# First norm of a decoder step: two of eight squares and one addition on GpSimd

### What does this kernel compute?

```python
def rms_norm(x, g):
    y = x * lax.rsqrt(jnp.mean(x * x, axis=-1, keepdims=True) + RMS_EPS)
    return y * g
...
xn = rms_norm(x, norm_mix_g)
z = xn @ w_in        # q, k, v and the three inputs of the short convolution
...                  # windowed attention and convolution, output projection,
...                  # second norm, SwiGLU, final norm
```

### What does the change do?

GpSimd, after its tables and a memset, squares tiles 7 and 6 of the input and adds the two squares. ScalarE's squares end at tile 5. VectorE adds the squares of tiles 1 to 5 and then GpSimd's sum. The waits count accordingly.

```diff
+        sq_pool = [work[:, 0:TOK], early[:, 0, 1, :]]
...
                 if u in FIRST_KEYS_BEHIND:
                     sp.wait_ge(raw_lo, KT)
-                    sp.wait_ge(sq_done, KT)
+                    sp.wait_ge(sq_done, KT - 2)
+                    sp.wait_ge(made, 3)
...
             pool.memset(q_blk[:, :, :, :], 0.0).then_inc(q_zeroed, 1)
-
-            pool.wait_ge(sq_added, KT - 1)
+            for k, square in ((7, sq_pool[0]), (6, sq_pool[1])):
+                pool.wait_ge(x_in[k], 16)
+                chain(pool.tensor_tensor(square, res[:, k, :], res[:, k, :], ALU.mult))
+            pool.tensor_tensor(sq_pool[0], sq_pool[0], sq_pool[1], ALU.add).then_inc(made, 1)
+
+            pool.wait_ge(sq_added, KT - 2)
             straight(2)
...
-                    pe.wait_ge(sq_added, KT - 1)
+                    pe.wait_ge(sq_added, KT - 2)
...
-            for k in range(1, KT):
+            for k in range(1, KT - 2):
                 raw_square(k)
...
-            for k in range(1, KT):
+            for k in range(1, KT - 2):
                 add_square(k)
+            dve.wait_ge(sq_added, KT - 3)
+            dve.wait_ge(made, 3)
+            dve.tensor_tensor(ssum, ssum, sq_pool[0], ALU.add).then_inc(sq_added, 1)
             mean_square(0)
```

### What does the profiler show before the change?

The page is one execution under the profiler, slowest core; times in us unless marked ns, Lnnn a source line. Parts: engine busy times, 40 slices in busy tenths (PEclk is TensorE's granted clock), DMA queues, the critical chain, the costliest instruction groups (busy, mean ns, idle before and its releaser), DMA issues.

```text
span 1222.2 us, 22827 instructions
## 1 busy us (share of the span) xinstructions
PE 1206.4 (99%) x9323; PEld 1142.8 (94%) x9323; DVE 604.0 (49%) x1013; ACT 429.3 (35%) x810; POOL 512.6 (42%) x436
## 2 busy tenths in 40 slices
PE   7999999999999999999999999999999999999998
PEld 6998779889877799999999999999999999999998
DVE  6798324315577632479442424341111179756665
ACT  6111120010378811255333333333333444345452
POOL 3346023233144442042897777777777640000020
PEclk9999999999999999999999999999999999999999
DMA  5487656343233142010535455543222485222223
GB/s 212 143 298 239 233 199 272 138 169 128 78 110 104 54 178 70 1 36 36 189 141 191 174 190 174 190 139 122 71 88 71 155 337 220 92 91 95 81 77 107
DMA packets 67800, 174.00 MB, mean 142 GB/s; under 512 B 7088, under 2 KB 24176, under 8 KB 63472
## 3 DMA queue, kind: packets, MB, share of 16 engines
q1 hardware_dynamic: 67552, 172.27, 40.5%
q10 hardware_dynamic: 144, 0.27, 0.1%
HBM read 132.01 MB, written 40.51 MB: 141 GB/s over the span
## 4 chain that ended last, share of the span: by engine, by line
PE 52%; DVE 1%; issue 0%; ACT 0%; DVEq 0%; ACTq 0%
PE ps L1406 11%; PE ps L1408 11%; PE ps L1407 11%; PE ps L1432 6%; PE ps L1433 6%; PE ps L1434 6%; DVE combo_b L1995 0%; DVE w_lo L2391 0%; PE ps L1286 0%; DVE norms L1990 0%; PE ps L1278 0%; PE ps L1306 0%; DVE late L2504 0%; PE ps L1296 0%; DVE raw L2409 0%
## 5 line engine op out<-in xcount | busy, mean ns | idle before, releaser
L1406 PE MATMUL ps<-combo,w_hi 128*128 128x264 f32 x672 | 191.1, 284 | 0.0
L1408 PE MATMUL ps<-combo,w_lo 128*128 128x264 f32 x672 | 190.8, 284 | 0.0
L1407 PE MATMUL ps<-combo,w_hi 128*128 128x264 f32 x672 | 190.4, 283 | 0.0
L944 PE MATMUL ps<-act_hi,w_hi 128*128 128x352 f32 x480 | 157.5, 328 | 8.7 <-DVE act_lo L2000 8.7
L946 PE MATMUL ps<-act_hi,w_lo 128*128 128x352 f32 x480 | 154.6, 322 | 0.0
L945 PE MATMUL ps<-act_lo,w_hi 128*128 128x352 f32 x480 | 154.5, 322 | 0.0
L1432 PE MATMUL ps<-hid,w_hi 128*128 128x264 f32 x536 | 152.7, 285 | 0.0
L1433 PE MATMUL ps<-hid,w_hi 128*128 128x264 f32 x536 | 152.4, 284 | 0.0
L1434 PE MATMUL ps<-hid,w_lo 128*128 128x264 f32 x536 | 152.3, 284 | 0.0
L853 POOL TENSOR_TENSOR w_lo<-w_stage,w_hi 128x512 fp32r<-128x512 f32 (+1 forms) x71 | 99.3, 1399 | 122.5 <-ACT w_hi L1508 122.4
L1408 PEld LDWEIGHTS ps<-combo,w_lo 128*128 128x128 f32 x672 | 126.4, 188 | 0.0
(11 more groups left out here) (427 smaller groups left out, 2993.9 us busy)
## 6 DMA issues: line engine op xcount, KB each, us to landing
w_stage<-in_w SPq DMA_DIRECT2D x61, 512.0 KB, 3.6
resid<-in_state_k SPq DMA_DIRECT2D x8, 1792.0 KB, 10.6
v_buf<-in_state_v SPq DMA_DIRECT2D x14, 1024.0 KB, 6.5
h_d<-evac SPq DMA_DIRECT2D x44, 264.0 KB, 2.1
norms<-in_w SPq DMA_DIRECT2D x22, 512.0 KB, 4.4
t_d<-norms SPq DMA_DIRECT2D x11, 1024.0 KB, 7.5
resid<-in_xT SPq DMA_DIRECT2D x16, 528.0 KB, 7.1
raw<-in_w SPq DMA_DIRECT2D x14, 512.0 KB, 3.8
```

What stands on the lines that cost most here:

```text
L944: pe.matmul(out, hi, rhs_hi, start=first, stop=False)
L1406: pe.matmul(out, hi[:, wk], x_hi[:, k, tk], start=(k == 0 and first), stop=False, skip_group_check=not first)
L1407: pe.matmul(out, hi[:, wk], x_lo[:, k, tk], start=False, stop=False, skip_group_check=not first)
L1408: mm = pe.matmul(out, lo[:, wk], x_hi[:, k, tk], start=False, stop=(k == 3), skip_group_check=not first)
```

### How long did it take before?

| what | value |
| --- | --- |
| median of three runs | 1224.08 us |
| the profiled execution: its time, its span | 1223.98 us, 1222.2 us |
| TensorE busy | 1206.4 us (99%) |
| VectorE busy | 604.0 us (49%) |
| ScalarE busy | 429.3 us (35%) |
| GpSimd busy | 512.6 us (42%) |
| mean granted clock of TensorE | 0.999 |

### What was expected?

TensorE was taken to bound the kernel; late low parts delay job 3 by 5.8 us and the sum adds nothing, so 1224.1 + 5.8 gives 1229.9 us. Predicted 1229.8 us, 8 times in 10 between 1227.0 and 1231.5.

### What happened to the run time?

The edit hardly moved the run time (+0.34%).

The changed kernel took 1228.36 us (median of seven runs, 1228.14 to 1228.91) against 1224.13 us (1223.96 to 1224.58): 4.2 us slower, ratio 1.0034, 95% interval 1.0025 to 1.0044. The profiled execution of the changed kernel took 1228.85 us, its span is 1227.0 us.

The account below looks back on a forecast made before the run.

Parts of the forecast that it names:

- TensorE bounds the kernel, and the work taken off ScalarE and VectorE has slack: Whole kernel: TensorE busy 1206.4 of 1222.2 us; sum ready at 29.7 us as TensorE comes, earlier gains at most about 0.1.
- GpSimd's reading operations and VectorE's operations with two SBUF inputs exclude one another: From GpSimd's start at 16.3 us: such operations do not run side by side; an earlier low part took 2.37, not 1.25 us.
- They alternate, and GpSimd gets in between queued operations of VectorE: From 16.65 to 27.6 us: GpSimd's squares and addition take turns with low parts of tiles 6, 7 and the weight.
- The way out that the prediction named: GpSimd between or after VectorE's queued operations, low parts within 1.3 us slack: time stays 1224.0 us; chance of same 0.10.
- Each turn of GpSimd takes about 2.5 us, and TensorE waits 1.5, 2.2 and 2.1 us, 5.8 us together: Before job 3: 1056 columns take about 2.5 us, scaled from 768 in 1.85; job 3 begins 5.8 us late.
- The sum is ready just in time: After six VectorE additions of 1.3 us: sum there at 35.4 us, TensorE comes at about 35.5, so nothing is added.
- Nothing later takes the delay up: Rest of the kernel: no later TensorE idle time absorbs the delay, so 1224.1 + 5.8 gives 1229.9 us.
- The waits might lower the clock: After TensorE's waits: a lower clock could cost 1 to 2 us more, on the high side; no separate chance given.

### Why was the prediction right, and which term was mis-sized?

The main cause is that GpSimd's three new operations (two squares and the addition of the two) and VectorE's operations with two inputs in SBUF take turns, and that VectorE's turns there are the low parts TensorE is waiting for, the remainders of the input tiles and of the weights that its float32 products need. VectorE's low parts of input tiles 6 and 7 went from 1.31 to 3.00 us and that of weight unit 1 from 1.23 to 3.47 us; TensorE's first job on that weight unit (job 3) began about 4.1 us late, and the kernel took 1228.36 us instead of 1224.13.

- *TensorE bounds the kernel, and the work taken off ScalarE and VectorE has slack.* Right. With that work taken away alone, and nothing in its place, the kernel took 1223.67 us against 1224.21 (ratio 0.9985 to 1.0004), which no gain and one of half a microsecond both fit. The sum was ready 2.4 us before TensorE came to it.
- *GpSimd's reading operations and VectorE's operations with two SBUF inputs exclude one another.* Right. With GpSimd's three operations alone added to the kernel before and their result unused, the three stretched durations came back and the kernel took 1229.63 us. With GpSimd writing for 6.4 us at the same place without reading, the low parts kept 1.2 to 1.3 us and the kernel took 1223.77 us. The Trainium skill, page "SBUF — State Buffer", section "Who interferes with whom", says this: "A DVE instruction with two SBUF inputs contends with a GpSimd instruction that reads SBUF", and not with one that only writes. Both halves agree with these runs, and so does the condition on VectorE: its additions with one input in SBUF and one in PSUM keep their 0.71 us beside a GpSimd operation that reads SBUF.
- *They alternate, and GpSimd gets in between queued operations of VectorE.* Right: three GpSimd operations, three stretched VectorE operations, and never two GpSimd operations in a row. The way out that the prediction named, GpSimd held back until VectorE has a gap, did not happen.
- *Each turn of GpSimd takes about 2.5 us, and TensorE waits 1.5, 2.2 and 2.1 us, 5.8 us together.* This is the step that missed. The turns added 1.69, 1.67 and 2.25 us to VectorE's starts, 5.61 us, where the prediction had 2.45, 2.4 and 2.4 us, 7.25 us. Less the 1.55 us of slack of the last low part the loss is 4.06 us, which fell on tile 6, tile 7 and job 3 with 0.6, 1.5 and 1.9 us. The 2.5 us were scaled from a recorded span on GpSimd, a subtraction of two buffers with 768 columns in 1.85 us. In that place VectorE's low part began 0.60 us behind the subtraction and took 1.12 us longer than the usual 1.25 us, so the subtraction kept it out until about 1.72 us after its own start; that scales to an estimated 2.4 us for 1056 columns, not far from the addition's 2.25 us. So most of the miss is in the squares: they were priced like an operation on two buffers and cost 1.7 us each. (0.1 us is a slip: at 0.162 us to a matmul TensorE needs tile 6 at 19.0 us, not 18.9, and the trace of the kernel before has 19.04; the prediction's own rows give 5.7 us.) The Trainium skill, page "Perfetto Trace Analysis", section "GPSIMD Engine Instruction", calls GpSimd's recorded spans unreliable and advises to time its instructions by their start-to-start spacing. That agrees here: the second square is recorded with 2.84 us, and from its start to the addition's it is 2.92 us, the same as between VectorE's starts, of which 1.25 us are VectorE's own low part and 1.67 us are left for the square.
- *The sum is ready just in time.* Right within 0.1 us: it was ready at 34.46 us and used at 34.51 us, when TensorE would have come to it at about 34.34 us.
- *Nothing later takes the delay up.* Right: the waits of TensorE behind the first stage are the same 0.5, 0.4 and 0.3 us as in the kernel before, and the 4.2 us stand at the end.
- *The waits might lower the clock.* Not with this change: waits of 0.49, 1.21 and 1.68 us left the granted clock at 1.00. With the squares started behind the low parts instead, one wait of 3.67 us did it.

Why the squares held VectorE for 1.7 us and the addition for 2.25 us isn't settled. The squares give GpSimd the same tile as both inputs and the addition two buffers; no run separated that.

### What carries over to other kernels?

Work given to an idle engine isn't free if its reads and those of a busy engine exclude each other: look at whether VectorE has operations with two SBUF inputs in that stretch, and how much slack those very operations have, before moving reads to GpSimd. Size such a collision from the start-to-start spacing of the blocked engine's operations in a place where it already happens and with the same kind of operation, not from GpSimd's recorded spans: here a square cost 1.7 us and an addition of the same length 2.25 us. Moving the work to a later place only moves the loss, if VectorE is dense there too: with the squares started behind the low parts, beside the additions that TensorE's next step needs, it cost 5.4 us in place of 4.2.

### What did the runs show of the hardware that was not expected?

With the squares started behind the low parts, one wait of TensorE of 3.67 us, after it had been busy at the full clock, was followed by a granted clock of 0.50 (1.2 GHz in place of 2.4 GHz) until about 37.7 us, and this cost 1.60 us, nearly half as much again as the wait. The Trainium skill, page "TensorE: Matmul & The Clock Gate", Part 1, has the clock fall to 1.2 GHz behind idle time and rise again with sustained work, and the windows of that kernel agree. Three waits in the changed kernel that add up to 3.38 us, with 9 matmuls between one and the next, left the clock at 1.00.
